# Two transformer blocks in one kernel: the gates' sigmoid as exp on ScalarE and reciprocal on VectorE

## What was changed

ScalarE computes exp(-(z + b)) in place of the sigmoid, with the bias tile negated once per layer on VectorE (`ngb` for `gb`). VectorE then adds one, bounds the sum at 3.0e38 and takes the reciprocal. In the first block this happens in `Z` (`gate_inverse`), in the step of the fill in which the second unit of the following chunk is done; ScalarE frees `lin` as before. In the second block the exponential stays in `lin`, VectorE adds and bounds it there and writes the reciprocal to `Z` (`gate_inverse_psum`), and only the reciprocal frees the half of `lin`. The semaphore `gate_ready` and VectorE's waits for it are gone; `gate_exp` tells VectorE that the exponentials are there.

```diff
--- before.py
+++ after.py
@@ -224,7 +224,7 @@
         silc, silc4 = sb("silc", 16), sb("silc4", 32, F32R)
         small = sb("small", 256)
         eps = sb("eps", 4)
-        gb = sb("gb", 24)
+        ngb = sb("ngb", 24)
         zero_w = sb("zero_w", 64, BF16)
 
         lin = ctx.enter_context(nc.psum_tensor("lin", [P, 2, 2 * CH], F32))
@@ -276,7 +276,7 @@
         y_hi = sem("y_hi")
         y_lo_done = sem("y_lo_done")
         gate_bias = sem("gate_bias")
-        gate_ready = sem("gate_ready")
+        gate_exp = sem("gate_exp")
         mem_landed = sem("mem_landed")
         bias_landed = sem("bias_landed")
         glu_ready = sem("glu_ready")
@@ -960,9 +960,9 @@
                 units_done()
                 for j in range(4):
                     b = d * 12 + br * 4 + j
-                    i = act.activation(zt(GATES + 8 * br + 4 * d + j), lin_tile(p, j), ACT.Sigmoid, bias=gb[:, b:b + 1])
+                    i = act.activation(zt(GATES + 8 * br + 4 * d + j), lin_tile(p, j), ACT.Exp, bias=ngb[:, b:b + 1], scale=-1.0)
                 i.then_inc(lin_free[p], 1)
-                act.drain().then_inc(gate_ready, 1)
+                act.drain().then_inc(gate_exp, 1)
                 yield
 
             def first_fill():
@@ -1171,10 +1171,9 @@
                     act.activation(s, s, ACT.Exp, bias=stat(n, "minus")[:, m:m + 1], accum_out=stat(n, "total")[:, m:m + 1])
                 act.drain().then_inc(exp_done, 1)
 
-            def gates_out(p, dst):
+            def gate_exps(p):
                 units_done()
-                act.activation(dst, lin[:, p, :], ACT.Sigmoid).then_inc(lin_free[p], 1)
-                act.drain().then_inc(gate_ready, 1)
+                act.activation(lin[:, p, :], lin[:, p, :], ACT.Exp, scale=-1.0).then_inc(gate_exp, 1)
 
             def second_fill():
                 yield from units(3)
@@ -1190,7 +1189,7 @@
                     yield
                     yield from units(2)
                     hi_part()
-                    gates_out(1, zt(S2 + 4 * (i % 2), 4))
+                    gate_exps(1)
                     yield
                     yield from units(2)
 
@@ -1239,13 +1238,13 @@
                 act.wait_ge(yb_sum, t.next(yb_sum))
                 act.activation(small[:, 176:192], small[:, 160:176], ACT.Sqrt, scale=2.0 ** -16).then_inc(yb_std, 1)
                 hi_parts(3)
-                gates_out(1, zt(GB, 4))
+                gate_exps(1)
                 for h in range(2):
                     act.wait_ge(yb_trans, t.next(yb_trans))
                     act.activation(br_hi[:, (4 + 4 * h) * T:(8 + 4 * h) * T], wide_aux(h), ACT.Copy,
                                    scale=small[:, 20:21]).then_inc(yb_hi, 1)
                 hi_parts(4)
-                gates_out(0, zt(GB + 4, 4))
+                gate_exps(0)
                 hi_parts(4)
                 input_hi(in_hi[:, half(0)], lin[:, 1, :])
                 hi_parts(4)
@@ -1471,6 +1470,14 @@
                 i.then_inc(lin_free[0], 1)
                 settle()
 
+            def gate_inverse(br, d):
+                g = zt(GATES + 8 * br + 4 * d, 4)
+                dve.wait_ge(gate_exp, t.next(gate_exp))
+                dve.tensor_scalar(g, g, 1.0, HUGE, ALU.add, ALU.min)
+                settle()
+                dve.reciprocal(g, g)
+                settle()
+
             def first_fill(l):
                 yield from units(4 + 4 + 2)
                 lo_part()
@@ -1506,12 +1513,13 @@
                     yield
                     yield from units(2)
                     p = (i + 1) % 2
-                    middle = None
-                    if not isinstance(c, tuple):
+                    if isinstance(c, tuple):
+                        middle = lambda c=c: gate_inverse(*c)
+                    else:
                         middle = lambda c=c, p=p: modulation_bias(l, c, p)
 
             def first_layer(l):
-                copy(gb[:, :], par1("b_gate", l, 0, 24)).then_inc(gate_bias, 1)
+                dve.tensor_scalar(ngb[:, :], par1("b_gate", l, 0, 24), -1.0, None, ALU.mult).then_inc(gate_bias, 1)
                 lo_parts(8)
                 fill = first_fill(l)
                 advance(fill, 1)
@@ -1529,7 +1537,6 @@
                     if g % 2:
                         output_lo(g // 2)
                 modulation_bias(l, LATE[-1], 1)
-                dve.wait_ge(gate_ready, t.next(gate_ready, 6))
                 merged = zt(MERGED, 8)
                 for d in range(2):
                     for br in range(3):
@@ -1742,6 +1749,13 @@
                     dve.scalar_tensor_tensor(dst, z, gain, three(k_st[:, :], 4), ALU.mult, ALU.mult).then_inc(lin_free[p], 1)
                 settle().then_inc(qk_done, 1)
 
+            def gate_inverse_psum(p, dst):
+                dve.wait_ge(gate_exp, t.next(gate_exp))
+                dve.tensor_scalar(lin[:, p, :], lin[:, p, :], 1.0, HUGE, ALU.add, ALU.min)
+                settle()
+                dve.reciprocal(dst, lin[:, p, :]).then_inc(lin_free[p], 1)
+                settle()
+
             def conv_taps(l, tap):
                 for k in range(4):
                     o, u, w = zt(S2 + 4 + k), lin_tile(1, k), par2("conv", l, 4 * (1, 0, 2)[tap] + k)
@@ -1774,7 +1788,7 @@
                 settle().then_inc(x_ready, 1)
                 yield
                 for i in range(4):
-                    out, gate = zt(MG + 4 * (i % 2), 4), zt(S2 + 4 * (i % 2), 4)
+                    out, gate = zt(MG + 4 * (i % 2), 4), zt(S2, 4)
                     yield from units(1)
                     lo_part()
                     if i == 0:
@@ -1785,10 +1799,10 @@
                     yield
                     yield from units(2)
                     lo_part()
+                    gate_inverse_psum(1, gate)
                     yield
                     lo_part()
                     units_done()
-                    dve.wait_ge(gate_ready, t.next(gate_ready))
                     if i < 2:
                         tt_(out, lin[:, 0, :], gate, ALU.mult).then_inc(lin_free[0], 1)
                     else:
@@ -1913,16 +1927,17 @@
                     tt_(y[:, n], y[:, n], r[:, n].unsqueeze(2).to_broadcast([P, 8, P]), ALU.mult)
                 settle().then_inc(yb_norm, 1)
                 lo_parts(3)
+                gate_inverse_psum(1, zt(GB, 4))
                 for h in range(2):
                     o = slice((4 + 4 * h) * T, (8 + 4 * h) * T)
                     dve.wait_ge(yb_hi, t.next(yb_hi))
                     dve.scalar_tensor_tensor(br_lo[:, o], wide_aux(h), small[:, 20:21], br_hi[:, o].bitcast(F32),
                                              ALU.mult, ALU.subtract).then_inc(yb_ready, 1)
                 lo_parts(4)
+                gate_inverse_psum(0, zt(GB + 4, 4))
                 for d in range(2):
                     p = 1 - d
                     chunk_done(4)
-                    dve.wait_ge(gate_ready, t.next(gate_ready))
                     tt_(lin[:, p, :], lin[:, p, :], zt(GB + 4 * d, 4), ALU.mult)
                     settle()
                     tt_(lin[:, p, :], lin[:, p, :], zt(MG + 4 * d, 4), ALU.add)
```

## The computation

```python
# first block, each layer
proj = jnp.einsum('bsnw,nwd->bsnd', branches, w_branch)      # branches: three attentions, 8 heads each
gates = jax.nn.sigmoid(g.reshape(B, S, N_BRANCHES, D_MODEL) + b_gate)
merged = jnp.sum(gates * proj, axis=2)
return merged @ w_out
# second block, each layer, for the latent tokens and (first layer only) for the context
g_a, g_b, g_c = jnp.split(jax.nn.sigmoid(z[..., GATE:]), N_BRANCH, axis=-1)
m = g_a * (y_a @ wa) + g_b * (y_b @ wb) + g_c * (y_c @ wc)
return m @ wo
```

## Where the time went without the edit

| | |
|---|---|
| median of the runs | 3194.99 us |
| the profiled execution | 3196.45 us |
| its span on the core | 3194.7 us |
| TensorE matmuls busy | 2909.4 us (91%) |
| GpSimd busy | 2180.9 us (68%) |
| ScalarE busy | 1521.2 us (48%) |
| VectorE busy | 1135.5 us (36%) |
| mean granted TensorE clock | 0.955 |

### One profiled run, no edit

One profiled execution on the slowest core, in us unless ns is written; L12 is line 12 of the kernel. 1 busy time (PEld: TensorE's weight loads), 2 busy tenths in 40 slices (PEclk: granted clock), 3 DMA queues, 4 the chain that ended last, 5 costly groups with the idle time before them and its releaser, 6 DMA issues.

```text
span 3194.7 us, 50106 instructions
## 1 busy us (share of the span) xinstructions
PE 2909.4 (91%) x21088; PEld 2664.5 (83%) x21088; DVE 1135.5 (36%) x1855; ACT 1521.2 (48%) x1951; POOL 2180.9 (68%) x912
## 2 busy tenths in 40 slices
PE   7999979989999889878998997789989988899898
PEld 7877859978779689766998996668989977789898
DVE  2412331123214221233543343255524434453343
ACT  4665454446574544433554443335544433455343
POOL 6667778876668778845676885445576865567586
PEclk9999999999999999989999998889999989899899
DMA  6445455554445545533444553433344553334354
GB/s 215 140 151 178 158 168 182 185 188 143 155 148 192 171 165 181 189 119 120 146 154 137 184 179 116 137 101 130 131 161 146 185 167 118 113 132 159 125 185 146
DMA packets 136513, 495.27 MB, mean 155 GB/s; under 512 B 15072, under 2 KB 17760, under 8 KB 135136
## 3 DMA queue, kind: packets, MB, share of 16 engines
q1 hardware_dynamic: 131904, 480.53, 45.6%
q10 hardware_dynamic: 4384, 11.54, 1.1%
HBM read 488.86 MB, written 3.15 MB: 154 GB/s over the span
## 4 chain that ended last, share of the span: by engine, by line
PE 79%; DVE 8%; ACT 6%; issue 2%; POOL 1%; DVEq 1%; ACTq 1%; DMA 1%; SPq 0%
PE lin L425 17%; PE lin L426 16%; PE lin L427 16%; PE aux L425 4%; PE aux L427 4%; PE aux L426 4%; DVE k_st L1737 3%; ACT whi L897 2%; PE aux L495 2%; PE lin L451 2%; PE lin L452 2%; PE lin L453 2%; POOL wlo L404 1%; PE aux L797 1%; PE aux L568 1%
## 5 line engine op out<-in xcount | busy, mean ns | idle before, releaser
L404 POOL TENSOR_TENSOR wlo<-raw,whi 128x1024 fp32r<-128x1024 f32 x908 | 2180.7, 2416 | 998.6 <-ACT whi L897 997.7
L897 ACT ACTIVATE whi<-raw 128x1024 fp32r<-128x1024 f32 x908 | 950.1, 1057 | 1145.3 <-PE lin L427 855.1
L425 PE MATMUL lin<-in_hi,whi 128*128 128x256 f32 x3968 | 1162.5, 293 | 90.2 <-issue 33.3
L426 PE MATMUL lin<-in_lo,whi 128*128 128x256 f32 x3968 | 1138.0, 287 | 0.0
L427 PE MATMUL lin<-in_hi,wlo 128*128 128x256 f32 x3968 | 1136.9, 287 | 0.0
L425 PEld LDWEIGHTS lin<-in_hi,whi 128*128 128x128 f32 x3968 | 777.6, 196 | 132.0 <-issue 92.0
L426 PEld LDWEIGHTS lin<-in_lo,whi 128*128 128x128 f32 x3968 | 777.8, 196 | 4.6 <-issue 3.8
L427 PEld LDWEIGHTS lin<-in_hi,wlo 128*128 128x128 f32 x3968 | 776.8, 196 | 0.0
L425 PE MATMUL aux<-br_hi,whi 128*128 128x256 f32 x880 | 249.3, 283 | 7.6 <-DVE br_lo L1299 7.6
L426 PE MATMUL aux<-br_lo,whi 128*128 128x256 f32 x880 | 249.0, 283 | 0.0
L427 PE MATMUL aux<-br_hi,wlo 128*128 128x256 f32 x880 | 249.0, 283 | 0.0
(11 more groups left out here) (229 smaller groups left out, 3643.2 us busy)
## 6 DMA issues: line engine op xcount, KB each, us to landing
raw<-in_wstream SPq DMA_DIRECT2D x908, 512.0 KB, 3.3
Z<-in_rel ACTq DMA_DIRECT2D x2, 1536.0 KB, 8.6
Z<-in_mem_t ACTq DMA_DIRECT2D x2, 1024.0 KB, 6.9
kv_store<-Z ACTq DMA_DIRECT2D x2, 1024.0 KB, 7.2
Z<-kv_store ACTq DMA_DIRECT2D x2, 1024.0 KB, 12.5
x<-in_x_t SPq DMA_DIRECT2D x1, 1024.0 KB, 4.9
Z<-in_ctx_t SPq DMA_DIRECT2D x1, 1024.0 KB, 5.0
out_x<-x SPq DMA_DIRECT2D x1, 1024.0 KB, 3.9
```

Of the source, the lines that this page charges most:

```text
L404: pool.tensor_tensor(wlo[s][:, :], raw[s][:, :], whi[s][:, :].bitcast(F32), ALU.subtract).then_inc(lo_pool, 1)
L425: pe.matmul(out, wh, xh, start=start, stop=False, skip_group_check=True)
L426: pe.matmul(out, wh, xl, start=False, stop=False, skip_group_check=True)
L897: act.activation(whi[s][:, :], raw[s][:, :], ACT.Copy).then_inc(hi_ready, 1)
```

## Measured

The edit cost 1.6% of the run time.

With the change the kernel takes 3247.16 us, the median of 4 runs (3242.61 to 3250.5); before it takes 3195.72 us beside them (3192.73 to 3199.55). The ratio is 1.0163, 95% interval 1.015 to 1.0175: slower by 1.6%, 51 us. The forecast was 3254 us with a range of 3220 to 3284 us.

What follows compares the result with a forecast made beforehand. TensorE was taken to bound the kernel, busy for 91% of the span. Second-block stops 14.3 + 28.2, first block 4.4 and clock 12 gave 59 us, added to the median: 3254 us, range 3220 to 3284 us.

Steps and rivals of the forecast that it cites:

- Where the second block waits: Second block's attention gates: VectorE's pair frees `lin` late and TensorE stops; 14.3 us in the context pass, 14.1 per latent pass.
- The two gates after the attention are hidden: Second block, context pass: four TensorE units take 11.6 us, the pair with two subtractions about 10.6 us, so no cost.
- The reciprocal at 6.56 and 6.6 us: VectorE's 128x1024 reciprocal: 6.557 us out of PSUM, an estimated 6.6 us from SBUF.
- The signs: If right: 44 table loads, VectorE busy about 1375 us, TensorE idle 1 to 5 us after each of 12 gates.
- The tensor-scalar in SBUF at 2.0 us: First block, VectorE's add and bound on 128x1024: 2.0 us, the middle between ends of 0.4 and 3.4 us.
- First block, 2.2 us a layer: First block's heads: gains from removed loads against pairs holding up later values; +2.2 us per layer, +4.4 us for two.
- The clock, 12 us: Of 12 new attention stops, 7 followed by TensorE at half clock: 12 us, bounds 0 and 20 us.
- The sum: Whole kernel: 14.3 + 28.2 + 4.4 + 12 = 59 us more, 3254 us, 1.8% slower; 60%.
- the loads decide: Rival: table loads leave the first block's chain and pairs hide everywhere; 16 us faster, 3179 us; 5%.
- the stops don't touch the clock: Rival: TensorE's new stops cost only their own length; 47 us more, 3242 us; 20%.
- the weight stream runs dry: Rival: ScalarE, held behind pairs, can't round weights; 2 us at each of 18 places, 36 us more, 3290 us; 12%.

Runs made afterwards that it cites:

- first_only: The change in the first block alone, 12 of the 30 pairs, sigmoids with their table loads in the second block: 3201.01 us, 1.0021 of the kernel before.
- the half reciprocal: The changed kernel with the second block's 18 reciprocals over half of the tile (128x512): 3205.59 us, 1.003 of the kernel before.
- `lin` freed at once: The changed kernel, but in the second block ScalarE writes the exponential to `Z` and frees the half itself; the pair works in `Z`: 3251.79 us, ratio 1.0177.
- spread: The changed kernel, but in the second block's attention VectorE adds from `lin` into `Z`, then takes the reciprocal in pieces over several fill steps: 3225.54 us, ratio 1.0098.
- second_only: The change in the second block alone, 18 pairs, the first block keeping sigmoid and its loads: 3238.59 us, 1.0135 of the kernel before.
- tanh: The kernel before with each sigmoid as (tanh(x/2) + 1)/2, tanh on ScalarE, the addition in VectorE's existing multiplication, no reciprocal: 3181.54 us, ratio 0.9955.

## Looking back

### Why the prediction came out as it did, point by point

- **Where the second block waits: right.** The context pass's stops were forecast at 3.3, 3.2, 4.3 and 3.5 us. The steps are 2.57, 3.04, 4.49 and 3.40 us, with 0.3 us at the transposes behind the first (I had 0.6). With 0.90 us at a gate behind the attention and 1.34 us gained at the transposes there (L834, 1649.58 before) that is 13.4 us, against 14.3. In a latent pass 1.2 and 3.0 were forecast at gate 1 and at its transposes (3.0 in all; the terms given there add up to 2.5 only, since 2240.2 + 4.3 is 2244.5); measured 1.04 + 1.79, and another 1.03 us one head later, 3.9. The others: 3.3, 3.8 and 3.0 forecast, without rows that show how, 1.95, 4.28 and 2.30 measured, with 1.03 at the transposes after the attention. In the second of the passes one more of 1.07 us stands behind gate 2. With a gain of 0.77 us at one place that is 12.6 and 13.8 us, against 14.1 each.
- **"The two gates after the attention are hidden": nearly.** The step at the next writing of the half in the context pass is the 0.90 us at 1662.89. My cover was 1 us, or 1.3 us by my own figure for a matmul (96 x 0.124 us is 11.9, not 11.6); the run does not show which part of it was used up by what.
- **The reciprocal at 6.56 and 6.6 us: right**, 6.558 and 6.553 us. The second was not what its working gives: 6.85 ns for each of 1024 elements would be 7.0 us. The 6.6 us was in effect the row out of PSUM.
- **The signs.** 44 table loads, VectorE busy for 1372.3 us (about 1375 forecast), and 12 waits on L1756, of 0.79 to 4.42 us, were there as forecast. ScalarE's busy time fell by 62.7 us, near the 57.7 us of the loads.
- **The tensor-scalar in SBUF at 2.0 us: mis-sized.** It is 1.158 us in the mean, 0.681 at the least, 1.634 at the most. I let 128x256's 0.40 us stand as the lower end for four times the elements, and took the middle between two far ends. The pairs on the path, the last gates of the two layers, met the free case: 0.69 and 0.68 us.
- **First block, 2.2 us a layer: the mechanisms right, places and sizes not.** The loads' gain of 1.5 us was forecast at two places of a layer and is 1.57 at each of three. One of the first two places loses it again, the first in layer 0 (+1.49 at 201.40) and the second in layer 1 (+1.39 at 913.94). At the last gate the loss was forecast at 3.5 us, from the division to the next values. In the changed kernel that way is 10.69 us in both layers (269.67 to 280.36, 943.33 to 954.02). Before it was 7.39 us in layer 0 (273.54 to 280.93), so 3.3 us lost, but 6.19 us in layer 1 (943.35 to 949.54), so 4.5 us. I read one layer and took the other for the same. Before, TensorE was busy without a break for the last 3.5 us ahead of the values in both layers, and the clock there was at 0.50 for 6.8 us in layer 0 (from 273.4) and for 3.4 us in layer 1 (from 945.8); slower work covers more. In layer 1 of the changed kernel it had 5.99 us of idle time, in layer 0 3.35; in `first_only` it has 6.00 in layer 0 too, so the layers differ by where the clock fell. The two attentions grew by 4.2 and 2.9 us, 7.1 against 4.4, and the time at 0.50 in them by 13.6 us, which I had put at nothing. But four other kernels with this first block (`first_only`, the half reciprocal, `lin` freed at once, `spread`) have 2.0 to 4.4 us for the two together, so that my 4.4 was too low is not shown. What I had no term for is the stretch behind layer 1 (980 to 1510): it grew by 3.8 us, by 0.4 to 3.9 us in those four, and by nothing in `second_only`. The division and the values in layer 1 before, then the division in layers 0 and 1 after:

```profile
943.35 0.17 DVE L1398 RECIPROCAL small<-small 128x2 f32<-128x2 f32 x1 [1.18 <-ACTq L940]
949.54 0.65 PE L587 MATMUL aux<-probs,Z 128*64 128x256 f32 x2
...
269.67 0.17 DVE L1397 RECIPROCAL small<-small 128x2 f32<-128x2 f32 x1 [1.03 <-ACTq L940]
943.33 0.17 DVE L1397 RECIPROCAL small<-small 128x2 f32<-128x2 f32 x1 [1.03 <-ACTq L940]
```

- **The clock, 12 us: right in size.** I priced 7 of 12 stops as followed by 3.4 us at 0.50. Six were: three in the context pass (3.4 us each), two in the first latent pass (3.4 and 6.8), one in the second (6.8), 27 us, part of it idle. Before, there was none in the three attentions. At most half of it is lost, 13.6 us; what the delay grew between the steps of the three attentions is 50.1 - 39.8 = 10.3 us. In the three attentions of `second_only` it is 10 us too. Which of the 12 stops a stretch at 0.50 follows I could not say, and still can't (last section).
- **The sum: close, in part by luck.** 14.3 + 28.2 + 4.4 + 12 = 59 us were forecast; measured 13.4 + 26.4 + 7.1 + 10.3, and -6.0 us elsewhere: 51 us. The second block's stops came out 2.7 us under their terms and the clock at them 1.7 us under; the first block was 2.7 us over, which cancels the first of these. The 6 us that came back elsewhere are +3.8 us behind layer 1 of the first block and -9.5 us in the stretches behind the attentions of the second, of which 7.0 us lie from 1720 to 2200. The ten other kernels have -1.7 to +2.9 us there, so at least 5 of the 7 us are this execution's own and no effect of the change.
- **The rivals.** That the loads decide fell with the reciprocal's price. Its value of 16 us came near the 14 us that the two kernels gain which keep the saving and lose the reciprocal, but by luck: it had 2.6 us at each of six places, where 1.57 us was measured, and the latent passes and the clock made up the rest. That the stops don't touch the clock has the nearer number (3242 us; 3247 measured, 3254 forecast) and the wrong mechanism: the clock cost 10 us in the attentions. That the weight stream runs dry isn't seen. The group of a unit's first matmul on TensorE, before and then after, with its idle time by what ended it:

```profile
L425 PE MATMUL lin<-in_hi,whi 128*128 128x256 f32 x3968 | 1162.5, 293 | 90.2 <-issue 33.3 <-POOL wlo L404 20.9 <-DVE br_lo L1299 15.9
...
L425 PE MATMUL lin<-in_hi,whi 128*128 128x256 f32 x3968 | 1168.8, 295 | 120.9 <-issue 33.3 <-DVE Z L1756 30.8 <-POOL wlo L404 20.8
```

Waiting for `wlo` stays at 20.8 us, and the 30.7 us that the group's idle time grew by are the reciprocal's 30.8.

### What to carry to other kernels

An operation moved to an engine that is two thirds idle still costs what it overruns at its place: subtract the cover there (in the context pass about 5 us for a piece of 8), and expect the next consumer in that engine's order to be late once the first is freed. Where a function forces table switches, look first for an identity within the active table set whose leftover arithmetic fits into instructions that exist; here tanh gave all of the saving and the reciprocal cost 65 us, over four times as much. Read every repetition of a place that carries a term, since the way before can differ by a microsecond with the granted clock alone. And set a stretch's growth in one trace against a second kernel with the same code in it before giving it a cause: here 430 us without a changed instruction came out 5 us shorter in one execution.

### What the runs showed of the hardware that I had not expected

- **Reciprocal's time is nearly all elements.** 6.55 us for 128x1024, 3.36 for 128x512, 1.75 for 128x256, from PSUM and from SBUF alike, and 0.17 for 128x2: about 0.15 us and 6.25 ns for each element of a partition, an estimate from these four. A tensor-scalar of the same 128x1024 takes 1.23 us from PSUM and 0.68 us within SBUF when nothing is in its way.
- **The same tensor-scalar in SBUF takes 0.68 to 2.64 us.** In the kernel that frees `lin` at once GpSimd's subtractions of 2.42 us run beside it, and its median is 2.05 us. The Trainium skill ("SBUF — State Buffer", section "SBUF: two separate sides") says that VectorE, in its two-port modes, and GpSimd take one pair of ports as an exclusive lock, for a whole instruction each. The spread agrees: 2.64 - 0.68 = 1.96 us is less than one subtraction. With its input in PSUM the tensor-scalar never took more than 1.23 us (the 18 of the changed kernel and the 12 of `spread`), so a fixed 1.23 us can be better than 0.68 with a wait.
- **Tanh needs no load beside exp.** 44 loads in that kernel, as with exp alone, and 1.010 us for 128x1024 against 1.006 us. The Trainium skill ("ScalarE: Activation LUTs", section "Table sets: the hidden batching unit") lists tanh in the exponential's set; the trace agrees.
- **TensorE's clock after a stop.** 2.33 us of idle time were followed by 1.00, while 2.97, 4.42 and 3.16 us were each followed by some 3.4 us at 0.50. The length of the stop does not decide alone: the stop of gate 2 is 1.88 us in both latent passes, and in the first (ended at 2290.34) 3.4 us at 0.50 follow from 2291.7 on, in the second (ended at 2896.86) none. TensorE behind the second:

```profile
2896.90:2900.30 3.40, 3.40 (x29) 1.00 0.45 154
```

What decides I did not settle, and from one execution to the next it moved some 5 us of this kernel's time in a stretch without an edit.
